# Eleven convolution taps moved behind the key runs, keys announced by halves, the last attention turns in a written-out order with a buffer of their own

**Profile.** One profiled execution on the slowest core, in us unless ns is written; L12 is line 12 of the kernel. 1 busy time (PEld: TensorE's weight loads), 2 busy tenths in 40 slices (PEclk: granted clock), 3 DMA queues, 4 the chain that ended last, 5 costly groups with the idle time before them and its releaser, 6 DMA issues.

```text
span 407.0 us, 7147 instructions; the slowest of 8 cores (401.3 to 407.0 us)
## 1 busy us (share of the span) xinstructions
PE 379.7 (93%) x2872; PEld 360.1 (88%) x2872; DVE 248.2 (61%) x472; ACT 222.6 (55%) x380; POOL 112.5 (28%) x77
## 2 busy tenths in 40 slices
PE   5799999997999996979998999999999999999992
PEld 4799877796999995659998999999999999999991
DVE  0839898999686758433775986445443554553532
ACT  3676477755566756362765555455454546454431
POOL 1000021120220113400004553444345424444422
PEclk9599999999799999889999999999999999999998
DMA  7999999674888699600946556555555565566612
GB/s 205 327 310 283 274 142 143 174 162 112 192 203 231 153 300 300 112 2 3 278 134 206 181 183 184 180 194 174 199 166 196 166 201 200 186 194 201 206 50 105
DMA packets 22984, 75.43 MB, mean 185 GB/s; under 512 B 3556, under 2 KB 4196, under 8 KB 22824
## 3 DMA queue, kind: packets, MB, share of 16 engines
q1 hardware_dynamic: 18056, 58.45, 45.9%
q0 software_dynamic: 4320, 15.73, 18.2%
q10 hardware_dynamic: 576, 0.80, 0.7%
HBM read 72.77 MB, written 2.45 MB: 185 GB/s over the span
## 4 chain that ended last, share of the span: by engine, by line
PE 68%; DMA 13%; DVE 9%; ACT 4%; issue 4%; POOL 1%; POOLq 0%; ACTq 0%; DVEq 0%
PE s_psum L534 9%; PE s_psum L529 9%; PE s_psum L530 9%; PE a_psum L530 6%; PE a_psum L529 6%; DMA w_hi<-w_units 6%; PE a_psum L534 6%; DVE y L1171 4%; DMA comb<-band_bias 3%; DMA w_raw<-w_units 3%; PE r_psum L529 3%; PE r_psum L530 3%; PE r_psum L534 3%; DVE y L1193 2%; PE o_psum L530 2%
## 5 line engine op out<-in xcount | busy, mean ns | idle before, releaser
L470 POOL TENSOR_TENSOR w_lo<-w_raw,w_hi 128x1024 fp32r<-128x1024 f32 x32 | 80.3, 2509 | 142.6 <-ACT w_hi L839 142.6
L839 ACT ACTIVATE w_hi<-w_raw 128x1024 fp32r<-128x1024 f32 x80 | 84.4, 1056 | 26.6 <-DMA w_raw<-w_units 26.3
L1124 DVE TENSOR_TENSOR w_lo<-w_raw,w_hi 128x1024 fp32r<-128x1024 f32 x49 | 61.1, 1249 | 36.4 <-ACT w_hi L839 30.8
L529 PE MATMUL s_psum<-f_hi,w_hi 128*128 128x260 f32 x168 | 41.6, 284 | 0.8 <-ACT w_hi L839 0.8
L530 PE MATMUL s_psum<-f_lo,w_hi 128*128 128x260 f32 x168 | 41.3, 283 | 0.0
L1171 DVE SCALAR_TENSOR_TENSOR y<-u,cst,y 128x256 f32<-128x256 f32 x80 | 33.6, 480 | 0.7
L529 PEld LDWEIGHTS s_psum<-f_hi,w_hi 128*128 128x128 f32 x168 | 31.5, 188 | 1.0 <-issue 1.0
L492 POOL DMA_DIRECT2D w_lo<-w_units x15 | 13.8, 917 | 66.0 <-ACT w_lo L844 65.4
L530 PEld LDWEIGHTS s_psum<-f_lo,w_hi 128*128 128x128 f32 x168 | 31.7, 189 | 0.0
L481 POOL DMA_DIRECT2D w_hi<-w_units x15 | 10.7, 714 | 67.9 <-PE a_psum L534 58.8
L1090 ACT ACTIVATE p_hi<-tmp 128x260 fp32r<-128x260 f32 x22 | 9.3, 422 | 35.7 <-DVE tmp L1426 35.7
(11 more groups left out here) (312 smaller groups left out, 1080.5 us busy)
## 6 DMA issues: line engine op xcount, KB each, us to landing
w_raw<-w_units SPq DMA_DIRECT2D x80, 512.0 KB, 3.7
w_hi<-w_units POOLq DMA_DIRECT2D x15, 512.0 KB, 8.6
w_lo<-w_units POOLq DMA_DIRECT2D x15, 512.0 KB, 7.7
comb<-band_bias SPq DMA_DIRECT2D x8, 640.0 KB, 10.1
xh<-x_h SPq DMA_DIRECT2D x4, 482.0 KB, 7.9
xt_own<-x_t SPq DMA_DIRECT2D x3, 512.0 KB, 12.7
xt_halo<-x_t SPq DMA_DIRECT2D x1, 1536.0 KB, 11.1
xu<-x_u SPq DMA_DIRECT2D x4, 318.0 KB, 7.6
```

The lines of the kernel that those rows point to most:

```text
L470: pool.tensor_tensor(w_lo[:, n % SLOTS, :], w_raw[:, n % SLOTS, :], w_hi[:, n % SLOTS, :].bitcast(F32), ALU.subtract).then_inc(lo_done["po ...
L529: pe.matmul(out, wh, hi(k), start=start and k == kts[0], stop=False)
L839: act.activation(w_hi[:, n % SLOTS, :], w_raw[:, n % SLOTS, :], ACT.Copy).then_inc(hi_done, 1)
L1124: dve.tensor_tensor(w_lo[:, n % SLOTS, :], w_raw[:, n % SLOTS, :], w_hi[:, n % SLOTS, :].bitcast(F32), ALU.subtract).then_inc(lo_done["dve ...
```

**Timings so far.**

| | before |
|---|---|
| median of 3 runs | 408.14 us |
| the profiled execution's own time | 408.82 us |
| its span (slowest core, 5) | 407.0 us |
| spans of the eight cores | 401.3 to 407.0 us |
| mean granted TensorE clock | 0.968 to 0.985 |
| TensorE matmul busy | 379.7 us (93%) |
| VectorE busy | 248.2 us (61%) |
| ScalarE busy | 222.6 us (55%) |
| GpSimd busy | 112.5 us (28%) |
| DMA moved | 75.43 MB, mean 185 GB/s |

**Computes.**

```python
def trunk_layer(x, kv_past, conv_past, ...):
    z = rmsnorm(x, g_mix) @ w_in                       # 1024 -> 3*512 + 2*512
    q, k, v, u = jnp.split(z, [512, 1024, 1536], axis=-1)
    # prompt: 8 heads of 64, each query chunk of 64 sees its own and the 8 chunks before
    # sample: the 32 decoded frames see 512 cached keys and their own
    o_attn = chunk_attend(q, k, v, bias, valid)        # softmax(q k^T / 8 + rel. bias) v
    # u = a * sigmoid(g); causal depthwise convolution of 31 taps, LayerNorm, silu
    o_conv, new_conv = conformer_conv(u, conv_past, w_dw, b_dw, ln_g, ln_b)
    x = x + jnp.concatenate([o_attn, o_conv], axis=-1) @ w_out
    h = rmsnorm(x, g_ffn)
    return x + (jax.nn.silu(h @ w_gate) * (h @ w_up)) @ w_down
```

**Patch.** VectorE now has 52 tap instructions ahead of the first run, 9 between the first runs (in three places instead of four), and three in each of the first turns instead of two, so that the last falls in turn 7 instead of turn 4; the groups of ScalarE's products are added every 4 taps instead of every 5. ScalarE announces the high part of a run after each of its two halves, and VectorE takes the low part by halves; the small copies for the sample (`qx`, `kx`) go behind it, with a semaphore of their own. From turn 11 on the loops are written out on all three engines: turn 12 goes ahead of the third pair's weighted sum, the weighted sums of the third and fourth pair are cut in two parts, the column sums of the LayerNorm come after turn 14 instead of after turn 12, the table load comes after the last copies, and the weighted sum of the sample comes behind turn 16. The fourth pair's transposed shares go to a buffer of their own. Two negations of weight units move from GpSimd to VectorE.

```diff
-GROUP_AT = {12 + 5 * g: g for g in range(GROUPS)}
+GROUP_AT = {12 + 4 * g: g for g in range(GROUPS)}
-TAPS_U, TAPS_RUN = 5, 63
-RUN_TAPS, TURN_TAPS = 3, 2
+TAPS_U, TAPS_RUN = 5, 52
+RUN_TAPS, TURN_TAPS = 3, 3
...
+        pT_last = place(at, "pT_last", [P, 2, 6, OWN])
...
+        def turned_shares(n):
+            return pT_last if n == FT - 1 else pT
...
 GpSimd, add_raw(n):
-                if n < POOL_NEGATES:
+                if n < DVE_NEGATES:
                     pool.wait_ge(negated, n + 1 - CAST_FROM)
                 else:
-                    pool.wait_ge(hi_landed[n % SLOTS], 16 * cast_count(n))
-                    pool.tensor_scalar(w_lo[:, n % SLOTS, :], w_hi[:, n % SLOTS, :].bitcast(F32), -1.0, None,
-                                       ALU.mult).then_inc(negated_pool, 1)
-                    pool.wait_ge(negated_pool, n + 1 - POOL_NEGATES)
+                    pool.wait_ge(negated_dve, n + 1 - DVE_NEGATES)
...
 TensorE:
-            def weigh(n):
+            def weigh(n, parts=(1, 2, 3, 4, 0, 5)):
...
-                        last = pe.matmul(o_psum[half(e), q0:q1], v[:, j, c:c + HD], pT[:, e, j, q0:q1],
-                                         start=j == 1, stop=j == 5)
-                last.then_inc(pv_done, 1)
+                        last = pe.matmul(o_psum[half(e), q0:q1], v[:, j, c:c + HD],
+                                         turned_shares(n)[:, e, j, q0:q1], start=j == 1, stop=j == 5)
+                if parts[-1] == 5:
+                    last.then_inc(pv_done, 1)
...
+            score(12)
+            score(13)
+            turn(11)
+            score(14)
+            turn(12)
+            weigh(2, (1, 2, 3))
+            score(SAMPLE_TURN)
+            turn(13)
+            weigh(2, (4, 0, 5))
+            score(16)
+            turn(14)
+            for k in range(FT):
+                pe.wait_ge(ln_squared, k + 1)
+                last = pe.matmul(bank(7)[:, 0:W], ones_c[:, :], ln_squares(k), start=k == 0, stop=k == FT - 1)
+            last.then_inc(ln_var, 1)
+            turn(SAMPLE_TURN)
+            turn(16)
+            weigh_sample()
+            weigh(3, (1, 2, 3))
             turn_sample()
-            weigh(FT - 1)
+            weigh(3, (4, 0, 5))
...
 ScalarE, pack_high(r):
-                last.then_inc(run_hi, 1)
+                    last.then_inc(run_hi, 1)
...
+            for t in (11, 12):
+                exponential(t + 1)
+                copy_turned(t)
+            exponential(14)
+            ln_square(2)
+            ln_square(3)
+            copy_turned(13)
+            exponential(SAMPLE_TURN)
+            take_high(2)
+            copy_turned(14)
+            exponential(16)
+            act.wait_ge(ln_var, 1)
...
+            copy_turned(SAMPLE_TURN)
+            copy_turned(16)
+            act.preload_act_table_set(SILU)
...
 VectorE, pack_low(r):
-                dve.wait_ge(run_hi, r + 1)
                 for e in range(2):
+                    dve.wait_ge(run_hi, 2 * r + e + 1)
...
-            for r in range(AHEAD):
+            for r in range(AHEAD - 1):
                 evacuate(r)
                 if r:
                     pack_low(r - 1)
-                if r < AHEAD - 1:
+                if r < AHEAD - 2:
                     taps(tapped, min(tapped + RUN_TAPS, DVE_TAPS))
                     tapped = min(tapped + RUN_TAPS, DVE_TAPS)
+            pack_low(AHEAD - 2)
+            evacuate(AHEAD - 1)
             shift(0)
             normalize(0)
             pack_low(AHEAD - 1)
...
+            shift(12)
+            shift(13)
+            normalize(12)
+            negate(W_OUT + 3)
+            shift(14)
+            normalize(13)
+            ln_centre(2)
+            ln_centre(3)
+            shift(SAMPLE_TURN)
+            normalize(14)
+            take_low(2)
+            negate(W_OUT + 4)
+            shift(16)
+            normalize(SAMPLE_TURN)
+            normalize(16)
+            dve.wait_ge(ln_root, 1)
```

More of the change, by code:

```diff
@@ L99 @@
 V_TAPS += [(c, t) for t in range(2, TAPS - GROUPS) for c in range(FT)]
-GROUP_AT = {12 + 5 * g: g for g in range(GROUPS)}
+GROUP_AT = {12 + 4 * g: g for g in range(GROUPS)}
 DVE_TAPS = len(V_TAPS)
-TAPS_U, TAPS_RUN = 5, 63
-RUN_TAPS, TURN_TAPS = 3, 2
-LN_SUM, LN_MEAN, LN_VAR = 7, 9, 12
+TAPS_U, TAPS_RUN = 5, 52
+RUN_TAPS, TURN_TAPS = 3, 3
+LN_SUM, LN_MEAN = 7, 9
 X_BANK = 5
@@ L109 @@
 NEGATE_AT = {0: W_QK + 6, 1: W_QK + 7, 4: W_OUT, 5: W_OUT + 1, 8: W_OUT + 2}
-POOL_NEGATES = W_OUT + 3
+DVE_NEGATES = W_OUT + 3
 HIGHS_X1 = [(W_OUT + a, W_OUT + b) for a, b in ((5, 5), (5, 6), (6, 7), (7, 8), (8, 9), (9, 10), (10, 11), (11, 12))]
@@ L285, in build @@
         lo_landed = [sem(f"lo_landed{i}") for i in range(SLOTS)]
-        negated, negated_pool = sem("negated"), sem("negated_pool")
+        negated, negated_dve = sem("negated"), sem("negated_dve")
         hi_done = sem("hi_done")
@@ L316, in build @@
         keys_done, run_evac, run_hi, run_lo = sem("keys_done"), sem("run_evac"), sem("run_hi"), sem("run_lo")
+        x_packed = sem("x_packed")
         scored, shifted, exped, normed = sem("scored"), sem("shifted"), sem("exped"), sem("normed")
@@ L649, in score_sample @@
                 pe.wait_ge(cache_in[0], 16)
-                pe.wait_ge(run_lo, RUNS)
+                pe.wait_ge(x_packed, 2 * FT)
                 for n in range(FT):
@@ L667, in turn @@
                 last.then_inc(turned, 1)
-            def weigh(n):
[L671 to L675, removed]
+            def weigh(n, parts=(1, 2, 3, 4, 0, 5)):
+                if parts[0] == 1:
+                    pe.wait_ge(t_copied, TURN_OF[4 * n + 3] + 1)
+                    if n:
+                        pe.wait_ge(out_lo, n)
+                for j in parts:
                     q0, q1 = {0: (0, P), 5: (P, OWN)}.get(j, (0, OWN))
@@ L733, in _ @@
             score(0)
-            for t in range(NTURN):
+            for t in range(THREE):
                 if t + AHEAD < RUNS:
@@ L741, in _ @@
                     column_mean(bank(7)[:, 0:W], ones_c, ssum[:, 0:W]).then_inc(ln_mean, 1)
[L742 to L746, removed]
+                score(t + 1)
                 if t and pv_pair(t - 1) is not None:
                     weigh(pv_pair(t - 1))
-                if t == NTURN - 1:
-                    weigh_sample()
                 turn(t)
[L753 to L758, removed]
+            score(12)
[17 more added lines that the diff above has]
+            weigh(3, (1, 2, 3))
             turn_sample()
-            weigh(FT - 1)
+            weigh(3, (4, 0, 5))
             for j in (0, 1, 3, 4, 2):
@@ L1000, in copy_turned @@
                 n, e = divmod(h, 2)
-                if n and e == 0 and p == 0:
+                if 0 < n < FT - 1 and e == 0 and p == 0:
                     act.wait_ge(pv_done, n)
-                act.activation(pT[:, e, p:p + 5, p * P:(p + 1) * P], src[:, 0:BAND].rearrange("p (j n) -> p j n", j=5),
+                act.activation(turned_shares(n)[:, e, p:p + 5, p * P:(p + 1) * P], src[:, 0:BAND].rearrange("p (j n) -> p j n", j=5),
                                ACT.Copy).then_inc(t_copied, 1)
@@ L1024, in _ @@
             pack_high(AHEAD - 1)
-            for t in range(NTURN):
+            for t in range(THREE):
                 if t + AHEAD < RUNS:
                     pack_high(t + AHEAD)
-                if t + 1 < NTURN:
-                    exponential(t + 1)
+                exponential(t + 1)
                 copy_turned(t)
[L1031 to L1034, removed]
                 if t >= 2 and pv_pair(t - 2) is not None:
@@ L1038, in _ @@
                     negate(NEGATE_AT[t])
[L1039 to L1046, removed]
+                if t == LN_MEAN:
+                    ln_square(0)
+                    ln_square(1)
+            for t in (11, 12):
+                exponential(t + 1)
+                copy_turned(t)
[8 more added lines that the diff above has]
+            act.wait_ge(ln_var, 1)
+            act.activation(ssum[:, 0:W], bank(7)[:, 0:W], ACT.Ln, bias=LN_EPS).then_inc(ln_log, 1)
+            act.wait_ge(ln_log, 1)
+            act.activation(ssum[:, 0:W], ssum[:, 0:W], ACT.Exp, scale=-0.5).then_inc(ln_root, 1)
+            copy_turned(SAMPLE_TURN)
+            copy_turned(16)
+            act.preload_act_table_set(SILU)
+            act.wait_ge(px_done, 1)
+            act.activation(sx[:, :], bank(7)[:, 0:P], ACT.Copy).then_inc(px_copied, 1)
             act.wait_ge(px_turned, 1)
@@ L1266, in pack_low @@
                 n, i, c0, c1, _ = run_of(r)
-                dve.wait_ge(run_hi, r + 1)
                 for e in range(2):
+                    dve.wait_ge(run_hi, 2 * r + e + 1)
                     if i == 0:
-                        r0 = 2 * OWN_S * n + OWN_S * e
-                        dve.tensor_copy(qx[half(e), n, r0:r0 + OWN_S], qT[half(e), OWN:W])
                         last = dve.tensor_tensor(q_lo[half(e), n % 2, e, :], qT[half(e), 0:OWN],
@@ L1275, in pack_low @@
```

(26 more changed lines are left out.)

**After the run.** The edit saved 0.88% of the run time.

| | before | after |
|---|---|---|
| median of all timed runs (11 each) | 409.16 us | 405.03 us (404.3 to 407.03) |
| ratio after / before | | 0.9912, 95% interval 0.9889 to 0.9935 |
| the profiled execution's own time | 408.82 us | 406.64 us |
| its span, slowest core | 407.0 us (core 5) | 404.6 us (core 6) |
| mean of the eight spans | 404.8 us | 399.6 us |

What follows compares the result with a forecast made beforehand. TensorE was taken to bound the kernel where the change acts, except at turn entry, the last turns and the seventh head's bias. 408.1 - 3.9 - 2.4 - 3.0 + 0.5 + 2.0 = 401.3 us; predicted 401.2, between 397.5 and 404.8.

Steps and rivals of the forecast that it cites:

- The wait at turn 0 goes: Entry into the attention turns: TensorE's whole wait for packed keys goes because VectorE reaches the runs earlier, winning 3.9 us.
- The slow clock after that pause goes: Just after the entry pause: 5.69 us at granted clock 0.57 would run at 1.00, winning 2.4 us.
- The third tap costs 0.5 us in the turns: Eight turns: moved taps cost VectorE about 0.4 us more each, roughly absorbed by its small waits for TensorE; 0.5 us charged.
- The seventh head's bias lands about 2 us later: Last turns: the last head's 640 KB, issued just ahead of the cached keys, delays this bias; TensorE waits, costing 2.0 us.
- The last turns give 3 us back: Last turns: written-out order and freed shared buffer recover 3 us of the 3.4 us idle and the slow clock.

**Why the prediction was wrong in size.**

The main cause of the measured outcome: the gain of 0.9% comes from what was changed beside the taps, mostly the last turns, and the moved taps, on which more than half of the forecast rested (3.9 + 2.4 - 0.5 - 2.0 of 6.8 us), bring nothing. Alone in the kernel before they gave a ratio of 1.0008 (0.9975 to 1.0041), and with only them put back the changed kernel stood at 0.9889 (0.9856 to 0.9922) against 0.9912 (0.9889 to 0.9935) with them. In that kernel with the taps put back, the mean core's last turns, from the scores of turn 14 to the output projection, were 4.7 us shorter than before, its entry and its turns 0.9 us each. Which part of the rest (the written-out order, the buffer of its own, the keys by halves, the two moved negations) won how much was not tried.

The moved taps do bring TensorE into the turns earlier, but two kinds of DMA transfers don't land sooner by as much. On the core that is slowest after, the second of two weight units landed at 113.4 us, where it had landed at 111.1. The seventh head's bias landed 0.7 us earlier in the mean of the eight cores, while turn 12 came 2.1 us earlier; from the slowest core before to the slowest after it landed 1.5 us later. With that bias issued ahead of the cached keys the changed kernel took 401.66 us, a ratio of 0.9847 (0.9829 to 0.9866), and with two weight negations later as well 400.07 us, 0.9782 (0.9739 to 0.9824): a gain was there and was being waited away.

Two steps failed. The first is the turns: the slow clock given back (2.4 us) less the third tap (0.5 us) should have won 1.9 us between turn 0 and turn 12, and this stretch became 0.6 us longer on the slowest core and 1.2 us on the mean core. The second is the landing of the seventh head's bias, put at 2.0 us: it cost 5.1 us on the slowest core. Term by term:

- **The wait at turn 0 goes, worth 3.9 us, because the taps are out of the way: the wait went, but the taps do not cover it alone.** It went on every core. The slowest core before started turn 0 at 102.71 us, the slowest after at 98.49; the mean core gained 3.2 us, because six of the eight had waited only 2.7. With the taps alone moved TensorE still stood 1.6 us there on every core, and turn 0 came 1.5 us earlier in the mean; with everything but the taps changed it stood 2.2 to 2.3 us, and turn 0 came about 1 us earlier. Only both together took the whole wait away. That the keys announced by halves are the other part is likely, and was not tried alone.
- **The slow clock after that pause goes, worth 2.4 us: too large.** The clock is at 1.00 there now. But 0.57 was seen on the one core with the longest wait, and the row just ahead of it, the pause itself, is at 0.75 and not at 1.00. Before the change, on the three cores whose clock stayed at the upper level (2.4 GHz), turn 0 to turn 12 took 54.05 us, and 54.4 on the mean core, so about 0.35 us was to be had there, and 1.1 us on the slowest core (55.14). That core worked 53.44 us in the stretch where a core at 1.00 worked 51.71, 1.7 us more, but stood 0.6 us less: part of what the slow clock costs is hidden behind other waits.
- **The third tap costs 0.5 us in the turns: too small, and not the whole of it.** With the taps alone moved, turn 0 to turn 12 took 55.0 us at a granted clock of 1.00, against 54.05: about 0.95 us. In the changed kernel with both transfers moved, the four quickest cores took 54.1 us, and with the taps put back seven cores took 53.4 to 53.6: about 0.65 us. The rest of the loss is weights. The whole change made turn 0 to turn 12 1.2 us longer on the mean core, 55.6 us, and moving the negations of two weight units to turns 1 and 3 took 1.1 us of that away (54.5 us): they had made ScalarE wait 3.6 us on the slowest core for weights that the earlier turns now reached too soon. That wait was not in the forecast.
- **The seventh head's bias lands about 2 us later, behind the last head's 640 KB: right mechanism, wrong size on the core that counts.** It landed 12.4 to 14.9 us after its issue on the eight cores before, and 11.8 to 18.2 us after. VectorE waited 0 to 5.9 us for it, 1.9 us in the mean of the eight cores, after 0 to 1.2 us before. The time is that of the slowest of eight cores, and in the profiled execution that is the core whose bias came last: turn 12 to the scores of turn 14 went from 4.14 us on the slowest core before to 9.23 us on the slowest after. The sum took one landing time for eight cores that differ by 6.4 us. With the last head's bias issued behind the seventh's, the seventh's landed 8.5 to 12.5 us after its issue and the longest wait for it fell to 1.0 us, though the time (403.39 us) did not clear the interval of the kernel after.
- **The last turns give 3 us back: right, a little more.** The scores of turn 14 to the output projection went from 19.8 to 15.8 us in the mean, and to 14.9 and 15.3 us in the two kernels with that bias issued first. On the slowest core TensorE works in 16.59 of 17.07 us there, where it had worked 17.22 of 20.60.

On the slowest core the terms close: 4.2 us earlier at turn 0, 0.6 lost in the turns (55.14 us before, 55.77 after), 5.1 lost at the bias, 3.5 won in the last turns, 0.4 in the rest, 2.4 us in all, against 6.8 forecast. On the mean core the bias cost only 1.2 us, less than forecast, and the turns are the term that is most off.

The long wait also costs what follows it. On the slowest core the granted clock is 0.72 from turn 12 to the scores of turn 14 and 0.85 in the last turns behind them. On the slowest core of each kernel with the bias issued first it is 1.00 in both stretches. The Trainium skill describes this in "TensorE: Matmul & The Clock Gate", section "HAM oscillation — how this bites in real kernels": waits for DMA drop the clock to half, so that the work behind each wait starts slow. The trace agrees: the first part of a pair's weighted sum, the same twelve matmuls each time, took 2.76 us for the third pair, right behind the wait and at a granted clock of 0.54, and 1.52 us for the fourth pair at 1.00.

```profile
165.92 2.76 PE L682 MATMUL o_psum<-pT,v 128*64 128x256 f32 x12
...
177.83 1.52 PE L682 MATMUL o_psum<-pT_last,v 128*64 128x256 f32 x12
```

```profile
165.90:168.70 2.80, 2.80 (x17) 1.34 (x20) 1.22 (x3) 2.13 (x5) 0.00 (x0) 0.54 1.00 162
...
177.83:179.30 1.47, 1.47 (x17) 0.80 (x13) 0.00 (x0) 1.03 (x2) 0.00 (x0) 1.00 0.38 72
```

On the queues, the Trainium skill says in "DMA: Bandwidth & Descriptors", section "Issuing engines are not separate DMA queues", that transfers run on the same 16 engines and interleave whichever engine started them. The traces agree: between 140 and 160 us on the slowest core before, 4.17 MB of SyncE's queue and 1.81 MB of GpSimd's went over the 16 engines at the same time, and between turn 12 and the scores of turn 14 the engines' busy share was 1.05 there and 1.07 to 1.08 with the bias first. In the kernel after, the bias landed 11.8 to 18.2 us after its issue behind these 2.6 MB (the cached keys and values and the last head's bias); issued ahead of the keys and values, 2 MB of them, it landed after 4.3 to 5.9 us, with nothing else changed.

What stays open: which part of the change beside the taps won what, and what the bias first would give with the taps where they were; neither was tried.

**What to carry to other kernels.**

Before counting a wait as won, follow what the engine reaches next: a transfer whose landing doesn't move with the work, or that gets a new neighbour ahead of it in a full queue, becomes the new wait. Two edits that shorten one wait can each leave a part of it, as the moved taps and the rest of the change did at turn 0, so try each alone before its price goes into a sum. On several cores take the landing time of the unluckiest core, not of the one in view, and look whether means and slowest core move alike. In an engine's in-order list, an operation that needs a transfer holds up finished work behind it, as the exponential of turn 12 did with the copy of turn 11 and the weight negations did with the turns.

**What the runs showed of the hardware that had not been expected.**

The same negation of a 128x1024 weight tile took GpSimd 2.78 us and takes VectorE 0.69 us. And a scaling of 128x640 elements that VectorE started while GpSimd worked on it took 1.22 us instead of 0.55 us. Before, then after:

```profile
159.66 2.78 POOL L489 TENSOR_SCALAR w_lo<-w_hi 128x1024 fp32r<-128x1024 f32 x1 [3.81 <-DMA w_hi<-w_units]
...
161.57 1.22 DVE L1310 TENSOR_SCALAR kT<-kT,stats 128x640 f32<-128x640 f32 x1
```

```profile
163.08 0.55 DVE L1335 TENSOR_SCALAR kT<-kT,stats 128x640 f32<-128x640 f32 x1
163.55 0.69 DVE L1379 TENSOR_SCALAR w_lo<-w_hi 128x1024 fp32r<-128x1024 f32 x1
```

The Trainium skill has this in "GPSIMD Engine Reference", section "1. Specifications": GpSimd's way into SBUF is shared with VectorE, with contention for some of VectorE's modes. The rows agree. So moving the two negations may be a part of what the last turns gained; it was not tried alone.

The second thing is the spread of landing times. The seventh head's bias, the same 640 KB behind the same transfers, was issued at 143.04 us on core 4 and at 142.71 us on core 6 in one execution of the kernel after. It landed 12.7 us after its issue on core 4, and 18.2 us after it on core 6 (shortest, median and longest of this one load):

```profile
DMA to landing us min/median/max: 12.7/12.7/12.7
```

```profile
DMA to landing us min/median/max: 18.2/18.2/18.2
```

The third is the clock behind equal pauses. Before the change six cores stood the same 2.7 us ahead of turn 0. In the 5.7 us behind it, in which TensorE worked without a gap, the granted clock was 1.00 on three of them (0, 4 and 7) and 0.70 on the other three (2, 3 and 6).
